# Sixteen row-scalings of x in the first stage, moved from VectorE to GpSimd

### Which function is being tuned?

```python
def _rmsnorm(x, w):
    xf = x.astype(jnp.float32)
    y = xf * lax.rsqrt(jnp.mean(xf * xf, axis=-1, keepdims=True) + EPS)
    return (y * w.astype(jnp.float32)).astype(x.dtype)

def _layer(x, ctx, c, c_ctx, norm_w, w_mod, b_mod, w_in, ...):
    shift, scale, gate = jnp.split(jax.nn.silu(c) @ w_mod + b_mod, 3, axis=-1)
    hx = _rmsnorm(x, norm_w) * (1 + scale[:, None]) + shift[:, None]
    a_h, a_b, a_c, a_z, q, k, v, r_z = _split_in(hx @ w_in)
    mod_c = jax.nn.silu(c_ctx) @ w_mod[:, :n_mod * d] + b_mod[:n_mod * d]
    hc = _rmsnorm(ctx, norm_w) * (1 + mod_c[d:2 * d]) + mod_c[:d]
    ...
```

### What does the change do?

The 16 multiplications of the tiles of `X` by `dtmp` leave VectorE's list, where they stood one by one between the pieces of `w_mod`, at the places that `X_AT` gave. They stand in GpSimd's list instead, in one row, behind one wait for the reciprocal. What the consumers wait for is unchanged: `x_scaled` counts the tiles.

```diff
-X_AT = {12: 0, 13: 1, 14: 2, 15: 3, 16: 4, 18: 5, 25: 6, 27: 7, 29: 8, 31: 9, 43: 10, 45: 11, 47: 12, 56: 13, 58: 14, 60: 15}
...
             pool.dma_start(lg[:], a["decays"].partition_broadcast(P)).then_inc(s["loads_p"], 16)
+            pool.wait_ge(s["norm_rstd"], 1)
+            for kt in range(KT):
+                tile = X[:, kt * 512:(kt + 1) * 512]
+                nc.gpsimd.tensor_tensor(out=tile, in0=tile, in1=dtmp[:], op=ALU.mult).then_inc(s["x_scaled"], 1)
...
                 if q == 11:
                     dve.wait_ge(s["norm_root"], 1)
                     V.reciprocal(out=dtmp[:], in_=zflat).then_inc(s["norm_rstd"], 1)
-                if q in X_AT:
-                    if X_AT[q] == 0:
-                        dve.wait_ge(s["norm_rstd"], 1)
-                    tile = X[:, X_AT[q] * 512:(X_AT[q] + 1) * 512]
-                    V.tensor_tensor(out=tile, in0=tile, in1=dtmp[:], op=ALU.mult).then_inc(s["x_scaled"], 1)
```

### Where does the old version spend its time?

The page is one execution under the profiler, slowest core; times in us unless marked ns, Lnnn a source line. Parts: engine busy times, 40 slices in busy tenths (PEclk is TensorE's granted clock), DMA queues, the critical chain, the costliest instruction groups (busy, mean ns, idle before and its releaser), DMA issues.

```text
span 2942.9 us, 45132 instructions
## 1 busy us (share of the span) xinstructions
PE 2885.8 (98%) x16565; PEld 2556.6 (87%) x16565; DVE 1829.1 (62%) x2354; ACT 1346.0 (46%) x1875; POOL 119.7 (4%) x129
## 2 busy tenths in 40 slices
PE   7999999999999999999999999999999999999999
PEld 4678888788888889998888899998999999988887
DVE  6868888888775346654446666665655555544465
ACT  6732222443443244444445577665544444444463
POOL 0000000010110000001101100000000000000000
PEclk8999999999999999999999999999999999999999
DMA  7855555444554335543334655556455555566655
GB/s 282 295 203 186 188 194 175 171 157 165 192 189 177 100 117 185 178 143 107 114 115 145 186 162 175 163 163 190 156 180 184 184 182 181 179 207 194 194 179 167
DMA packets 144749, 515.28 MB, mean 175 GB/s; under 512 B 16752, under 2 KB 16792, under 8 KB 142720
## 3 DMA queue, kind: packets, MB, share of 16 engines
q1 hardware_dynamic: 141264, 495.01, 51.0%
q0 software_dynamic: 3376, 18.77, 1.8%
HBM read 511.49 MB, written 2.22 MB: 175 GB/s over the span
## 4 chain that ended last, share of the span: by engine, by line
PE 87%; ACT 4%; DVE 4%; issue 3%; DMA 2%; POOL 0%; ACTq 0%; DVEq 0%; SPq 0%
PE main L1824 47%; PE main L1817 33%; PE aux L1776 2%; DMA raw<-in_w_mod 1%; ACT w_hi L626 1%; DVE w_lo L1104 1%; PE aux L1968 1%; PE aux L1977 1%; DVE gates L1167 1%; PE aux L2044 1%; ACT gates L664 0%; PE aux L2081 0%; PE main L2192 0%; PE aux L2028 0%; PE aux L1980 0%
## 5 line engine op out<-in xcount | busy, mean ns | idle before, releaser
L1104 DVE TENSOR_TENSOR w_lo<-raw,w_hi 128x1024 fp32r<-128x1024 f32 (+1 forms) x836 | 1012.5, 1213 | 840.3 <-ACT w_hi L626 830.2
L626 ACT ACTIVATE w_hi<-raw 128x1024 fp32r<-128x1024 f32 (+1 forms) x836 | 858.4, 1031 | 1243.8 <-PE main L1824 709.1
L1824 PE MATMUL main<-w_hi,act_hi 128*128 128x512 f32 (+1 forms) x1408 | 530.7, 377 | 3.2 <-DVE scores L1328 1.5
L1824 PE MATMUL main<-w_hi,act_lo 128*128 128x512 f32 (+1 forms) x1408 | 521.7, 371 | 0.0
L1824 PE MATMUL main<-w_lo,act_hi 128*128 128x512 f32 (+1 forms) x1408 | 521.4, 370 | 0.0
L1817 PE MATMUL main<-h_hi,w_hi 128*128 128x256 f32 x1408 | 398.8, 283 | 1.1 <-DVE h_lo L1250 1.1
L1817 PE MATMUL main<-h_lo,w_hi 128*128 128x256 f32 x1408 | 398.5, 283 | 0.0
L1817 PE MATMUL main<-h_hi,w_lo 128*128 128x256 f32 x1408 | 398.4, 283 | 0.0
L1824 PE MATMUL main<-w_hi,quarters 128*128 128x384 f32 (+1 forms) x1280 | 357.5, 351 | 0.0
L1817 PE MATMUL main<-act_hi,w_hi 128*128 128x256 f32 (+1 forms) x960 | 320.7, 334 | 2.1 <-DVE act_lo L1207 1.3
L1817 PE MATMUL main<-act_hi,w_lo 128*128 128x256 f32 (+1 forms) x960 | 319.3, 333 | 0.0
(11 more groups left out here) (307 smaller groups left out, 3292.2 us busy)
## 6 DMA issues: line engine op xcount, KB each, us to landing
raw<-in_w_ffn_up SPq DMA_DIRECT2D x176, 512.0 KB, 4.0
gates<-in_w_side SPq DMA_DIRECT2D x128, 512.0 KB, 3.5
raw<-in_w_in_ret SPq DMA_DIRECT2D x128, 512.0 KB, 4.2
raw<-in_w_in_conv SPq DMA_DIRECT2D x120, 512.0 KB, 4.1
raw<-in_w_out SPq DMA_DIRECT2D x96, 512.0 KB, 3.5
raw<-in_w_ffn_down SPq DMA_DIRECT2D x88, 512.0 KB, 4.2
raw<-in_w_mod SPq DMA_DIRECT2D x64, 512.0 KB, 4.6
raw<-in_w_sb SPq DMA_DIRECT2D x64, 384.0 KB, 3.2
```

Source lines behind the costliest of these rows:

```text
L626: A(w_hi[:, slot, 0:w], raw[:, slot, 0:w], ACT.Copy).then_inc(hi_split, 1)
L1104: V.tensor_tensor(out=w_lo[:, slot, 0:w], in0=raw[:, slot, 0:w], in1=w_hi[:, slot, 0:w].bitcast(F32), op=ALU.subtract).then_inc(lo_split, 1)
L1824: ins = mm(bank[:, c0:c1], x, w_part[:, slot, j * n + c0:j * n + c1], start=(k == 0 and j == 0 and i == 0), stop=(k == per - 1 and j == 1 ...
```

### How fast was the old version?

| | before |
|---|---|
| median of 3 runs | 2945.14 us (2941.79 to 2945.61) |
| the profiled execution, its own time | 2944.74 us |
| its span | 2942.9 us |
| TensorE, matmul | 2885.8 us busy (98%) |
| TensorE, weight load | 2556.6 us (87%), overlapping |
| VectorE | 1829.1 us (62%) |
| ScalarE | 1346.0 us (46%) |
| GpSimd | 119.7 us (4%) |
| DMA | 515.28 MB, mean 175 GB/s |

### What did the forecast say?

The prediction took VectorE to bound the first stage where the moved work lands; 13 - 3.6 - 2.8 - 2 = 4.6 us later gave about 2950 us, range 2939 to 2959 us.

### What happened to the run time?

New time over old: 1.0034, so close to no change.

| | before | after |
|---|---|---|
| median of 7 runs | 2945.14 us (2941.79 to 2946.37) | 2954.76 us (2952.75 to 2955.48) |
| the profiled execution, its own time | 2944.74 us | 2955.45 us |
| its span | 2942.9 us | 2953.7 us |
| VectorE busy | 1829.1 us | 1834.0 us |
| GpSimd busy | 119.7 us | 150.5 us |

The kernel became 0.34% slower: ratio 1.0034, interval 1.0024 to 1.0044; the medians are 9.6 us apart. VectorE lost 16 multiplications and is busy 4.9 us longer.

What follows compares the result with a forecast made beforehand.

Steps and rivals of the forecast that it cites:

- The path: First stage, where the moved work lands: VectorE is the limit, and its delay holds up everything behind, with nothing given back.
- The collision: While GpSimd's 27 us row runs, about 12 VectorE tiles each take 1.1 us longer: 13 us lost.
- The multiplications gone before 75 us (3.6 us): Six multiplications taken off VectorE before 75 us, 3.6 us in all, set against the 13 us lost.
- VectorE's idle time there (2.8 us): VectorE's idle time where GpSimd's row lands, 2.8 us, set against the 13 us lost.
- The 2 us to be won from the ten later multiplications: Of 6.0 us of later multiplications taken off VectorE, 2 us count as won, TensorE being nearly full then.
- GpSimd's own pace delays nobody: GpSimd's multiplications end about 74 us; consumers start after 63 us and need them in order, so none waits.
- The opposite case: First stage: tiles seldom collide, GpSimd fits into VectorE's gaps, most of 9.6 us arrives: 2938 us; chance of faster 0.2.

### Why was the prediction right, and which terms were off?

**The main cause.** The kernel is 9.6 us slower (ratio 1.0034) because the GpSimd multiplications and VectorE's tiles hold each other up over reading SBUF, for 31 us in which VectorE sets the pace: its 128x1024 tile takes 2197 ns there instead of 1221 ns. This is shown, not only argued: the same number of reading multiplications added to the untouched kernel, with nobody waiting for them, made it 11.2 us slower, while a GpSimd row of 32.69 us that only writes left the tile at 1220 ns and the time as it was (ratio 1.0001).

**The path.** The prediction said that VectorE is the limit where the moved work lands, and that a delay there reaches the end undiminished. Right: the input of TensorE's first products (the first `act_lo`) came 10.6 us later, the end of the stage 11.2 us, the span 10.8 us. TensorE's granted clock was lower meanwhile: 0.73 and 0.57 of full speed from 43 to 62 and from 62 to 75 us, against 0.91 and 0.74 before, a mix of its levels of 1.2 and 2.4 GHz, while it waited for VectorE (busy 6.87 of 13.00 us in the second stretch, 10.85 before). VectorE had next to no idle time there, so the lower clock did not hold it up, and as the delay hardly grew after 80 us, no further loss shows behind it.

**The collision was put at 13 us and took 16.3.** The size of one collision was right: 2.32 us was foreseen for a tile of 1.22 us, 2.20 us was measured. Summed over 47 to 79 us: 11 tiles 0.98 us longer are 10.7 us, one `a_lo` 1.1 us, four TENSOR_SCALAR 0.96 us longer 3.8 us, one 8-column instruction 0.7 us. The prediction counted long tiles only, 12 of them, and so missed that short instructions lose about as much time each, and most for their length; the last two kinds are 4.5 us of the 16.3. GpSimd's row, put at 27 us, took 30.91 us.

**The multiplications gone before 75 us (3.6 us) and VectorE's idle time there (2.8 us)**, which the prediction set against the collision, were sized rightly. Six multiplications, 0.60 us apart from what follows them, stood before the first `act_lo`, and the idle time up to there was 1.30, 0.33 and 1.00 us, 2.6 us in all. So 16.3 - 3.6 - 2.6 = 10.1 us later; 79.91 - 69.31 = 10.6 us were measured, 0.8 us of which came from before the row.

**The 2 us to be won from the ten later multiplications did not come.** Of 6.0 us taken off VectorE there the prediction counted 2 us as won, and no more since TensorE is nearly full by then. Between the first `act_lo` and the seventh `a_lo`, near the end of the stage, the kernel took 80.2 us before and 80.8 us after; VectorE's wait for ScalarE rose from 8.3 to 15.1 us in that stretch, and ScalarE in turn waits for weights from DMA (16.4 us before, 19.1 us after). Without any scaling on either engine the kernel took 2941.72 us against 2944.71 us (the kernel before over all its 26 runs), 3.0 us less, with an interval (0.9983 to 1.0002) that holds no change as well. So the term should have been near zero. Both mis-sized terms, 3.3 us and 2 us, point the same way: they take the forecast of 4.6 us to 9.9 us, and 9.6 us were measured. The range of 2939 to 2959 us reached from a gain of 6 us to a loss of 14 us, so it would have held with the wrong direction too; the sum had the direction right and half of the size.

**GpSimd's own pace delays nobody.** Right: with X scaled by VectorE and 16 multiplications on GpSimd that nobody used, the loss was no smaller (11.2 us), and in the trace after the change no wait between 40 and 175 us is put down to a tile from GpSimd.

**The opposite case,** that GpSimd fits into VectorE's gaps and most of the 9.6 us is won, does not hold here: VectorE had 2.8 us of gaps in all where GpSimd's row was to run. Where there are more, its first half holds: with six multiplications on VectorE and ten on GpSimd, spread over 75 to 151 us, the kernel took 2945.94 us against 2944.71 us, ratio 1.0006 (0.9996 to 1.0016), so next to nothing was lost, but nothing was won either.

The Trainium skill, page SBUF — State Buffer, section Who interferes with whom, states that a VectorE instruction with two SBUF inputs contends with a GpSimd instruction that reads SBUF and not with one that only writes it. The traces agree for the 128x1024 tile: 2197 ns beside multiplications, 1220 ns beside memsets, 1221 ns alone. Why TENSOR_SCALAR, which reads one tile and two columns, was held up as well (1369 against 408 ns) no run here isolates.

### What carries over to other kernels?

Idle time on GpSimd is not free time for VectorE: before moving work between them, look in the trace for a place where both already run operations on two tiles, and read how much longer the VectorE instruction takes there than alone. Charge that extra time to each VectorE instruction that will run while GpSimd is busy, and not only to the long ones: here a tile of 1221 ns and a TENSOR_SCALAR of 408 ns each lost about 1 us, and only two instructions with one input in PSUM got through unharmed. Relief of an engine counts only where the others wait for that engine; here that was so for the first 30 us, and later the time it gained went into waiting for ScalarE. In this kernel the moved work was close to free only in stretches with idle time on VectorE, and there it won nothing either.

### What did the runs show of the hardware beyond that?

In steady collision the two engines take turns. Here are GpSimd and VectorE of the kernel after (start, duration, what):

```profile
58.12 6.72 POOL L540 TENSOR_TENSOR X<-X,dtmp 128x512 f32<-128x512 f32 x3
59.16 4.54 DVE L1107 TENSOR_TENSOR w_lo<-raw,w_hi 128x1024 fp32r<-128x1024 f32 x2
```

Three multiplications in 6.72 us are 2.24 us each, and two tiles in 4.54 us about 2.2 us each with the overlap taken off: one for one, at a period 0.2 us under the sum of what each takes alone (1.29 and 1.13 us, 2.42). A turn lasts nearly a whole instruction: `mod_a`, which takes 168 ns alone, began at 68.43 us, in the midst of a GpSimd multiplication that ran from 67.01 to 69.26 us, and ended with it, at 69.28 us.

What a VectorE instruction loses by a turn hardly depends on its own length. When 16 multiplications with both inputs from one tile were added on GpSimd to the kernel before, VectorE's 128x1024 tile went from 1.22 to 2.06 us and the 128x512 tile from 0.68 to 1.52 us, 0.84 us more for both. It depends on what GpSimd runs: beside the change's multiplications, with two different inputs, the held-up 128x1024 tiles took 2.28 to 2.31 us. That is part of why the 16 with both inputs from one tile made a shorter row, 27.52 against 30.91 us; the shorter instructions that they met on VectorE are another part, and the two shares were not separated.
